# Loading each unit of weights as a transfer of 120 rows and one of 8

## What was changed

A unit that was loaded by one transfer of 128 rows is loaded by two: rows 0 to 119 with the semaphore it had, and rows 120 to 127 with a second one. Whoever waits for such a unit waits for both. The first two units and the last two are loaded as before.

```diff
+MOST = 120
...
         loaded = [sem(f"loaded{i}") for i in range(LOADS)]
+        rest_in = [sem(f"rest_in{i}") for i in range(LOADS)]
...
                 eng.wait_ge(loaded[u % LOADS], 16 * (u // LOADS + (1 if u % LOADS > 1 else 0)))
+                if u < HALVED:
+                    eng.wait_ge(rest_in[u % LOADS], 16 * (u // LOADS + (1 if u % LOADS > 1 else 0)))
...
-                    sp_eng.dma_start(loaded_unit(u), units[u]).then_inc(loaded[u % LOADS], 16)
+                    sp_eng.dma_start(loaded_unit(u)[0:MOST, :], units[u, 0:MOST, :]).then_inc(loaded[u % LOADS], 16)
+                    sp_eng.dma_start(loaded_unit(u)[MOST:P, :], units[u, MOST:P, :]).then_inc(rest_in[u % LOADS], 16)
```

## The computation

```python
n = rms_norm(h, norm1_w[l])
proj = n @ w_in[l]                                  # 1024 x 9248
y_a = ssd_branch(z, xbc, dt_raw, ...)
y_b = sgu_branch(uv + uv_b[l], ...)
p_a = y_a @ w_branch[l, :SSD_D_INNER]               # 2048 x 1024
p_b = y_b @ w_branch[l, SSD_D_INNER:]               # 1024 x 1024
h = h + (g_a * p_a + g_b * p_b) @ w_out[l]          # 1024 x 1024
n = rms_norm(h, norm2_w[l])
up = causal_dwconv(n @ w_up[l], conv_f_w[l], conv_f_b[l])   # 1024 x 5632
h = h + (jax.nn.silu(a_up) * v_up) @ w_down[l]      # 2816 x 1024
return rms_norm(h, final_norm_w)
```

## Baseline

| | before |
|---|---|
| device time, median of 3 | 389.42 us |
| profiled execution's own time | 387.67 us |
| its span (slowest core) | 385.6 us |
| spans of the 8 cores | 372.1 to 385.6 us |
| TensorE matmul busy | 331.5 us, 86% |
| VectorE / ScalarE busy | 186.8 / 122.4 us |
| DMA: bytes, mean rate | 94.30 MB, 245 GB/s |
| loads of weights in one transfer | 81 of 1024 KB, 14.2 us to landing (median) |

### Profiler output for the unedited kernel

The page is one execution under the profiler, slowest core; times in us unless marked ns, Lnnn a source line. Parts: engine busy times, 40 slices in busy tenths (PEclk is TensorE's granted clock), DMA queues, the critical chain, the costliest instruction groups (busy, mean ns, idle before and its releaser), DMA issues.

```text
span 385.6 us, 11248 instructions; the slowest of 8 cores (372.1 to 385.6 us)
## 1 busy us (share of the span) xinstructions
PE 331.5 (86%) x5098; PEld 274.3 (71%) x5098; DVE 186.8 (48%) x375; ACT 122.4 (32%) x214; POOL 25.3 (7%) x44
## 2 busy tenths in 40 slices
PE   5699849998899999989899778988767797789992
PEld 5477637886788898879788656777757785577760
DVE  2493398439013692159324887793300354322343
ACT  3640256337842374028421657110000100000003
POOL 1021000203000000001000100010000010000000
PEclk9999987999999999999999999999898999888887
DMA  7989999910079708970299995697999899999801
GB/s 153 250 239 353 325 330 333 357 46 2 3 246 304 324 3 266 301 309 4 79 319 323 331 379 210 180 291 247 315 333 332 297 296 328 332 342 336 337 2 27
DMA packets 15983, 94.30 MB, mean 245 GB/s; under 512 B 2048, under 2 KB 2304, under 8 KB 5568
## 3 DMA queue, kind: packets, MB, share of 16 engines
q1 hardware_dynamic: 15936, 93.59, 73.6%
HBM read 93.32 MB, written 0.26 MB: 243 GB/s over the span
## 4 chain that ended last, share of the span: by engine, by line
PE 60%; DMA 12%; DVE 10%; issue 9%; SPq 5%; ACT 3%; POOLq 0%; POOL 0%; ACTq 0%; DVEq 0%
PE narrow L1014 28%; DMA raw<-units 12%; PE wide L991 6%; PE wide L993 6%; PE wide L992 6%; PE wide L1298 4%; DVE xs L665 4%; SPq L327 2%; DVE wlo L606 2%; SPq L332 2%; DVE wide L654 1%; PE aux L1131 1%; SPq L326 1%; PE aux L1116 1%; PE aux L1077 1%
## 5 line engine op out<-in xcount | busy, mean ns | idle before, releaser
L1014 PE MATMUL narrow<-late,raw 128*64 128x66 f32 x1920 | 69.4, 237 | 18.3 <-issue 17.4
L1014 PEld LDWEIGHTS narrow<-late,raw 128*64 128x64 f32 x1920 | 67.2, 151 | 24.4 <-issue 23.2
L606 DVE TENSOR_TENSOR wlo<-raw,whi 128x512 fp32r<-128x512 f32 x56 | 38.5, 695 | 81.6 <-ACT whi L429 81.5
L991 PE MATMUL wide<-t,whi 128*128 128x512 f32 x160 | 66.8, 417 | 9.4 <-DVE xs L665 4.7
L993 PE MATMUL wide<-t,wlo 128*128 128x512 f32 x160 | 64.1, 401 | 0.0
L992 PE MATMUL wide<-t,whi 128*128 128x512 f32 x160 | 64.1, 401 | 0.0
L429 ACT ACTIVATE whi<-raw 128x512 fp32r<-128x512 f32 x56 | 33.8, 626 | 74.7 <-PE wide L993 42.6
L1014 PEld LDWEIGHTS narrow<-nwin,raw 128*64 128x64 f32 x1408 | 42.6, 137 | 6.5 <-issue 6.4
L1014 PE MATMUL narrow<-nwin,raw 128*64 128x66 f32 (+1 forms) x1408 | 44.5, 223 | 2.4 <-issue 2.4
L991 PEld LDWEIGHTS wide<-t,whi 128*128 128x128 f32 x160 | 31.0, 194 | 18.7 <-issue 10.1
L665 DVE SCALAR_TENSOR_TENSOR xs<-wide,par,xs 128x511 f32<-128x511 f32 (+2 forms) x60 | 39.8, 738 | 0.0
(11 more groups left out here) (192 smaller groups left out, 333.7 us busy)
## 6 DMA issues: line engine op xcount, KB each, us to landing
raw<-units SPq DMA_DIRECT2D x81, 1024.0 KB, 14.2
raw<-units SPq DMA_DIRECT2D x8, 256.0 KB, 8.0
raw<-units SPq DMA_DIRECT2D x4, 512.0 KB, 15.3
seg<-x_cols SPq DMA_DIRECT2D x4, 256.0 KB, 9.6
xw<-x_cols SPq DMA_DIRECT2D x3, 256.0 KB, 7.7
v_bias<-biases SPq DMA_DIRECT2D x1, 512.0 KB, 17.1
xs<-spatial SPq DMA_DIRECT2D x1, 264.0 KB, 5.4
xs<-spatial_b SPq DMA_DIRECT2D x1, 264.0 KB, 7.1
```

The lines of the kernel that those rows point to most:

```text
L606: V.tensor_tensor(low_unit(u)[:, part], loaded_unit(u)[:, part], high(q).bitcast(F32), ALU.subtract).then_inc(lo_ready, 1)
L991: MM(wide[:, f, :], high(q)[:, cut], th(k, 0, S), start=first, stop=False)
L1014: ins = MM(o[t * 64:(t + 1) * 64, f * n:(f + 1) * n], weights(u, kk, f * P + t * 64, f * P + (t + 1) * 64), rows(kk), start=first and kk = ...
```

## On the chip

New time over old: 1.2755, so slower.

The kernel takes 495.24 us after the change (median of 4, 493.78 to 499.14) against 389.48 us before (median of 4, 387.3 to 391.26): a ratio of 1.2755, 95% interval 1.2649 to 1.2861. In what follows, single times that are set side by side are of executions in which neither die lagged; only the run that writes 16 neighbouring partitions had none, and its time is used for a difference far larger than such a lag.

The account below looks back on a forecast made before the run. Weight transfers were taken to bound the kernel in two chain waits and from 270 to 352 us. Unchanged bytes and hidden issues and waits summed to near nothing; 2 us for uneven engines gave 392 us, from 383 to 408.

Parts of the forecast that it names:

- mean row of 400 ns: Late load-bound stretch: an 8 KB row takes an engine about 400 ns, at 319 GB/s and 97% busy.
- shared bandwidth: Late stretch: the 400 ns a row were mostly shared bandwidth, since a row took 360 ns from 216 to 232 us.
- nine rows at 360 ns: Engines with nine rows a unit: at 360 ns each they take 3.2 us, what a unit took before the change.
- slow way out: Rows stay at 400 ns: load-bound time grows an eighth, 3.2 + 2.5 us on waits, about 10 us late, giving 405 us.
- largest of its chances, 0.42: Whole kernel: chance 0.42 of slower by over 1%, against 0.38 for within 1% and 0.20 for faster.
- 15 engines and 8 engines: Each split unit: 120 rows go over 15 engines and 8 rows over 8, leaving one engine with none.
- the uneven load costs about 2 us: Split units: some engines carry 9 rows, some 8, one none; 2 us were added for this.
- the second transfer, its issue and its wait: SyncE's extra issue of about 0.33 us a unit is hidden within 2.9 us between issues; the second wait is hidden too.
- The 26 issues in 74.7 us: SyncE's load issues before the change: taken as 2.9 us apart, leaving room for one more issue a unit.
- The two load-bound waits on the chain: Waits for weights of 25.40 us at the start and 19.67 us from 147.76 us; loads bound the kernel there.
- today's load-bound stretches: The two waits on the chain and 270 to 352 us; elsewhere loads were said to run ahead of their use.

## Afterwards

### Why the prediction was wrong

The forecast was 392 us, from 383 to 408; the kernel took 495.24 us, 106 us more than the 389.48 us before. A row is the packet of 8 KB that one engine moves into one partition; packets in flight are all those that a core has under way at one time.

- **The main cause, which the prediction did not have.** A row written by one DMA engine takes 565 ns (median) after the change and 309 ns before, with 15 or more packets in flight, and 309 ns in both with one to four in flight. The split into 120 and 8 rows changes not only how many rows each engine has but which ones it has at one time, and the second is enough to make rows slow: with one transfer of 128 rows, 16 engines and 8 rows each, but described as blocks of 8 neighbouring rows, one for each engine, a row took 572 ns and the kernel 462.56 us, 73 of the 106 us that were lost. Where the rows go in SBUF decides it: with 16 rows at a time read from the same addresses, a row took 732 ns when written to neighbouring partitions and 555 ns when written 8 partitions apart, both with 16 packets in flight. The reading is that engines which write to one part of SBUF at one time slow each other. It is inferred from these runs, since which engine wrote which partition stands in no trace here.
- **What the Trainium skill has on it.** The Trainium skill (SBUF - State Buffer, Door 1: the DMA port swizzle) puts partitions in groups of four on 16 ports, p and p + 32 on the same one. The Trainium skill (DMA: Bandwidth & Descriptors, The descriptor swizzle) says that in a transfer of all 128 partitions each engine writes one port. The 309 ns before agree; with blocks of 8 two engines would share a port, 618 ns as an estimate from twice 309, and 572 were measured; with 16 neighbours the estimate from the ports is 1236 ns, and 732 were measured.
- **The step that failed.** The prediction saw a mean row of 400 ns in the late stretch of the kernel before (300 to 352 us) and put what is above 360 ns down to shared bandwidth; it took 360 ns, from a better stretch, as the row's own time, and let nine rows at 360 ns make 3.2 us a unit, the pace of before. The row time was the mis-sized term: 557 ns in the mean after the change. A unit of 128 rows then came every 4.7 us in the late stretch (350 to 440 us). The prediction's slow way out, 405 us, kept rows at 400 ns and was too low for the same reason. A time of a row that was read from one assignment of rows to engines was used for another. The largest of its chances, 0.42, was on a slower kernel, and that came true; but it had been given for a load that is an eighth longer on some engines, not for slower rows.
- **Right: 15 engines and 8 engines.** Each unit now ends with 23 small packets (under 512 B) in place of 16, which is 15 + 8. **Wrong: that the uneven load costs about 2 us.** The change takes 33 us more than the 462.56 us of the kernel with even blocks of 8, at the same row time (557 against 560 ns in the mean). It has 14.83 packets in flight where the even blocks have 16.09, a ratio of 1.085, and the time with 8 or more in flight is 426.4 against 396.8 us, a ratio of 1.075. So about 30 us of loading go with the uneven engines. The change with 112 and 16 rows, by which all 16 engines have 8 rows a unit again, agrees: it took 458.9 us, with rows of 545 ns in the mean. This third of the loss is worked out from the traces; no run had uneven engines without the slow rows.
- **Right: the second transfer, its issue and its wait cost nearly nothing.** With each unit in two transfers of 1920 and 128 columns, all 128 rows in both, the kernel took 387.75 us beside 385.39. (The 26 issues in 74.7 us stand 3.0 us apart, not 2.9; nothing hangs on it.)
- **The two load-bound waits on the chain were not all that could grow.** Two waits for weights, 45 us in all, became five of 154 us, and a wait of 34.45 us for a smaller load among the weights came in: loads that had run ahead fell behind their use. The sum went by today's load-bound stretches, and a slower load makes new ones.
- **DRAM.** With the rows of the weights 12 KB apart in place of 8 KB the changed kernel took 498.0 us, and rows took 572 ns with blocks 72 KB apart too, so reads 64 KB apart are not the cause. Two kernels that read DRAM alike and wrote to different partitions differed, 732 against 555 ns a row.

### What to carry to other kernels

Load whole tiles of 128 partitions in one transfer; if one must be cut, cut it by columns, which left the time as it was, and not by rows: 120 and 8, 112 and 16, and 16 at a time all lost 15% or more (with rows of 8 KB and all 8 cores loading). Before a price per row or per byte is carried over to another split, ask whether the split keeps the same rows on the same engines. A share of DMA near 1 says nothing of the rate: 0.97 went with 319 GB/s before and 0.96 with 224 after. Read the GB/s beside it.

### What the runs showed of the hardware that was not expected

- Before, two rows of three took 305 to 313 ns (309 ns is 26.5 GB/s), with up to 16 packets in flight, and no row of 8 KB in any run took under 307 ns; the mean of 388 ns came from a tail.
- A transfer of 128 rows is not safe by its row count alone: described on the source side as 16 blocks of 8 rows with a gap, it ran at 233 GB/s.
- An issue to partitions 8 apart took SyncE 589 ns (median) and one to neighbouring partitions 418 ns, so that eight issues a unit set the pace. The shortest took 492 and 310 ns. A load landed 3.0 us after its issue in the first kernel and 19.2 us in the other (medians), so the two were not issued under the same conditions, and how much of the difference is due to the target is open.
